# Attention chunks of a streaming encoder layer: probabilities padded to two whole key blocks, keys held in 128-row buffers with zeros in the other half

**Profile.** One profiled execution on the slowest core, in us unless ns is written; L12 is line 12 of the kernel. 1 busy time (PEld: TensorE's weight loads), 2 busy tenths in 40 slices (PEclk: granted clock), 3 DMA queues, 4 the chain that ended last, 5 costly groups with the idle time before them and its releaser, 6 DMA issues.

```text
span 5200.0 us, 87802 instructions; the slowest of 8 cores (5177.9 to 5200.0 us)
## 1 busy us (share of the span) xinstructions
PE 4992.1 (96%) x26064; PEld 2307.2 (44%) x26064; DVE 2990.7 (58%) x4737; ACT 1868.4 (36%) x3601; POOL 966.7 (19%) x1169
## 2 busy tenths in 40 slices
PE   7789999999999999999999999999999999999989
PEld 3334444444444444444444444444444444444434
DVE  2455456565565656556565565655656565565654
ACT  1234323343342434424344243443424334242421
POOL 1323112121211112112121111212211121121210
PEclk9898899999999999999999999999999999999999
DMA  9999665544545555444644545545445544545433
GB/s 166 191 229 212 161 194 154 182 150 148 181 144 175 153 177 158 140 161 136 200 152 156 178 118 184 165 145 182 147 167 152 186 153 144 185 144 175 131 126 105
DMA packets 299376, 846.02 MB, mean 163 GB/s; under 512 B 34896, under 2 KB 55696, under 8 KB 298928
## 3 DMA queue, kind: packets, MB, share of 16 engines
q1 hardware_dynamic: 255888, 755.72, 44.0%
q0 software_dynamic: 43040, 84.68, 10.9%
HBM read 847.93 MB, written 77.09 MB: 178 GB/s over the span
## 4 chain that ended last, share of the span: by engine, by line
PE 82%; DVE 5%; issue 4%; DMA 4%; ACT 3%; POOL 1%; DVEq 0%; ACTq 0%; SPq 0%; POOLq 0%
PE ps_all L713 21%; PE ps_all L688 21%; PE ps_all L693 20%; PE ps_all L739 6%; PE ps_all L843 4%; PE ps_all L822 4%; DMA ringB<-w_big 2%; PE ps_all L727 1%; PE ps_all L791 1%; ACT rt L980 1%; PE ps_all L851 1%; DMA small_bf<-ringS 1%; PE ps_all L803 1%; DVE h L1109 1%; DVE sm L1151 1%
## 5 line engine op out<-in xcount | busy, mean ns | idle before, releaser
L713 PE MATMUL ps_all<-ringB,hid 128*128 128x512 bf16 x5632 | 1266.8, 383 | 36.1 <-DMA ringB<-w_big 36.1
L713 PEld LDWEIGHTS ps_all<-ringB,hid 128*128 128x128 bf16 x5632 | 545.4, 99 | 698.1 <-issue 85.2
L1070 DVE SCALAR_TENSOR_TENSOR ft<-ft,ps_all 128x512 f32<-128x512 f32 x704 | 482.3, 685 | 596.8 <-ACT ft L875 594.7
L875 ACT ACTIVATE ft<-ps_all 128x512 f32<-128x512 f32 x704 | 420.9, 598 | 975.2 <-PE ps_all L688 971.4
L693 PE MATMUL ps_all<-hf,ringB 128*128 128x512 bf16 x2816 | 678.9, 385 | 21.1 <-DVE ft L1070 20.9
L688 PE MATMUL ps_all<-xh,ringB 128*128 128x512 bf16 x2816 | 669.4, 381 | 24.1 <-DMA ringB<-w_big 24.1
L693 PE MATMUL ps_all<-xh,ringB 128*128 128x512 bf16 x2816 | 666.2, 379 | 19.7 <-DVE ft L1070 19.7
L688 PE MATMUL ps_all<-hf,ringB 128*128 128x512 bf16 x2816 | 683.8, 387 | 0.0
L1046 DVE SCALAR_TENSOR_TENSOR h<-h,ps_all 128x512 f32<-128x512 f32 x384 | 263.5, 686 | 707.9 <-PE ps_all L713 630.6
L1073 DVE TENSOR_TENSOR hid<-ft,ps_all 128x512 bf16<-128x512 f32 x704 | 484.3, 688 | 185.5 <-PE ps_all L693 141.5
L693 PEld LDWEIGHTS ps_all<-hf,ringB 128*128 128x128 bf16 x2816 | 277.5, 99 | 368.8 <-issue 66.0
(11 more groups left out here) (161 smaller groups left out, 4786.0 us busy)
## 6 DMA issues: line engine op xcount, KB each, us to landing
ringB<-big_bf SPq DMA_DIRECT2D x923, 512.0 KB, 4.1
ringS<-small_bf SPq DMA_DIRECT2D x512, 256.0 KB, 4.2
ringB<-w_big POOLq DMA_DIRECT2D x101, 512.0 KB, 19.2
h<-x SPq DMA_DIRECT2D x64, 512.0 KB, 5.6
big_bf<-ringB SPq DMA_DIRECT2D x64, 512.0 KB, 16.4
y<-h SPq DMA_DIRECT2D x64, 512.0 KB, 6.3
xh<-xt POOLq DMA_DIRECT2D x15, 1024.0 KB, 11.4
ringB<-big_bf SPq DMA_DIRECT2D x57, 256.0 KB, 4.6
```

Of the source, the lines that this page charges most:

```text
L713: op = pe.matmul(o, hd[:, f, s * 128:s * 128 + nt], big_slot(e)[:, (f % 4) * 512:(f % 4 + 1) * 512], start=f == 0, stop=f == NF - 1)
L875: act.activation(o, psum[i % NBANK_B][:, 0:width(t)], AF.Tanh, scale=0.5).then_inc(S["FUt"], 1)
L1070: dve.scalar_tensor_tensor(f, f, 1.0, go, ALU.add, ALU.mult).then_inc(S["evac"], 1)
```

**Timings so far.**

| what | value |
|---|---|
| time, the undisturbed one of two executions | 5202.62 us |
| profiled execution: its time | 5201.73 us |
| its span on the slowest core (core 5) | 5200.0 us |
| spans of all cores | 5177.9 to 5200.0 us |
| granted TensorE clock, mean of each core | 0.981 to 0.987 |
| busy: TensorE / VectorE / ScalarE / GpSimd | 96% / 58% / 36% / 19% |
| chain that ended last: TensorE / VectorE / DMA / ScalarE / GpSimd | 82% / 5% / 4% / 3% / 1% |
| L780 scores, 64x192 (mean of one) | x504, 249 ns |
| L791 transposes, 128x128 out / 64 rows out | x512, 221 ns / x512, 227 ns |
| L803 values, 128 rows in / 64 rows in | x254, 298 ns / x254, 295 ns |
| L993 copy out of PSUM, 128x512 | x256, 584 ns (median) |
| L1362 GpSimd, keys into kT, 128x512 | x16, 1491 ns |

**Reference program.**

```python
def _sink_attention(q, kb, vb, sinks, valid):
    s = jnp.einsum('bncvgd,bnkvd->bnvgck', q, kb).astype(jnp.float32) * (HEAD_DIM ** -0.5)
    if valid is not None:
        s = jnp.where(valid[None, :, None, None, None, :], s, NEG_INF)
    sink = sinks.astype(jnp.float32).reshape(N_KV_HEADS, GROUP)[None, None, :, :, None, None]
    m = jnp.maximum(jnp.max(s, axis=-1, keepdims=True), sink)
    pr = jnp.exp(s - m)
    denom = jnp.sum(pr, axis=-1, keepdims=True) + jnp.exp(sink - m)
    w = (pr / denom).astype(vb.dtype)
    return jnp.einsum('bnvgck,bnkvd->bncvgd', w, vb)

def _layer(x, p, pos, k_past, v_past, conv_prev, h_prev, prm):
    h = _layer_norm(ALPHA * x + 0.5 * _swiglu(x, ...), prm['ln1_g'], prm['ln1_b'])
    z = h @ prm['w_in']
    q, k = _rope(...), _rope(...)
    attn = _sink_attention over chunks; hs = _rglru(...)
    mix = jnp.concatenate([attn, lru], axis=-1) @ prm['w_out']
    h = _layer_norm(ALPHA * h + mix, prm['ln2_g'], prm['ln2_b'])
    h = _layer_norm(ALPHA * h + 0.5 * _swiglu(h, ...), prm['ln3_g'], prm['ln3_b'])
    y = h + jax.nn.sigmoid(h @ prm['w_ple_gate']) * (p @ prm['w_ple'])
```

**Change tried.** The keys of kv head 0 stand in rows 0 to 63 of one buffer and those of kv head 1 in rows 64 to 127 of another, with zeros in the other half of each; one product of 128 rows and 2x192 columns gives both kv heads of a pair. The probabilities lie in a padded buffer with 64 zero columns on either side of the 192, so that every chunk is two whole key blocks of 128; PT makes eight transposes of 128x128, PC is one copy of 128x1024, and PV takes 128 rows each time. GpSimd writes the keys in two halves of 64 partitions and clears the zeros once at the start; the sample's keys, queries and values move into a buffer of its hidden units, and its cache is loaded later (step SK).

```diff
-    kT = sb("kT", [128, 128 + TILE], BF16)
+    kT = sb("kT", [128, 2, 128 + TILE], BF16)
-    Pn = sb("Pn", [128, 4, 192], BF16)
+    Pn = sb("Pn", [128, 4 * 256 + 64], BF16)
...
+    def halves(t, c):
+        return (1,) if t == 0 and c < 2 else (0, 1)
+
+    def pn_half(c, i, half):
+        at = i * 256 + half * 128 + (64 if c % 2 == 0 else 0)
+        return Pn[:, at:at + 128]
...
                 for pr in range(2):
-                    for kv in range(2):
-                        r0 = kv * 64
-                        op = pe.matmul(psum[bb[kv]][:, pr * 192 + lo:(pr + 1) * 192],
-                                       q[r0:r0 + 64, pr, :],
-                                       kk_[r0:r0 + 64, c * 64 + lo:c * 64 + 192], start=True, stop=True)
+                    op = pe.matmul(psum[bb[pr]][:, 0:384].rearrange("p (v k) -> p v k", v=2)[:, :, lo:192],
+                                   q[:, pr, :], kk_[:, :, c * 64 + lo:c * 64 + 192], start=True, stop=True)
...
-                for blk, r0, col, nk in blocks(t, c):
+                if plan.ordinal[st] == 0:
+                    pe.wait_ge(S["ready_pool"], 1)
+                for half in halves(t, c):
                     for i in range(4):
-                        off = (0 if nk == 128 else 512) + i * 128
-                        op = pe.transpose(psum_bf[b][r0:r0 + nk, off:off + 128], Pn[:, i, col:col + nk], ident[:, :])
+                        off = half * 512 + i * 128
+                        op = pe.transpose(psum_bf[b][:, off:off + 128], pn_half(c, i, half), ident[:, :])
...
-                two = blocks(t, c)
-                for n_, (blk, r0, col, nk) in enumerate(two):
+                two = halves(t, c)
+                for half in two:
                     for kv in range(2):
-                        off = (0 if nk == 128 else 512) + kv * 256
+                        off = half * 512 + kv * 256
                         op = pe.matmul(psum[b][kv * 64:(kv + 1) * 64, 0:256],
-                                       vv[r0:r0 + nk, blk, kv * 64:(kv + 1) * 64],
-                                       PTs[r0:r0 + nk, off:off + 256], start=n_ == 0, stop=n_ == len(two) - 1)
+                                       vv[:, c // 2 + half, kv * 64:(kv + 1) * 64],
+                                       PTs[:, off:off + 256], start=half == two[0], stop=half == 1)
...
-                for blk, r0, col, nk in blocks(t, c):
-                    off = 0 if nk == 128 else 512
-                    op = act.copy(PTs[r0:r0 + nk, off:off + 512], psum_bf[b][r0:r0 + nk, off:off + 512])
-                    if (blk, r0, col, nk) != blocks(t, c)[-1]:
-                        op.then_inc(S["act_mid"], 1)
-                op.then_inc(S["PC"], 1)
+                off = halves(t, c)[0] * 512
+                act.copy(PTs[:, off:1024], psum_bf[b][:, off:1024]).then_inc(S["PC"], 1)
...
-                    pool.tensor_tensor((kTs if t == SMP else kT)[:, 128:128 + T], rt[:, 0, 0:T], rt[:, 1, 0:T],
+                    pool.wait_ge(S["pool_mid"], mid[0])
+                    after_mid(pool.tensor_tensor(to[0:64, 0, 128:128 + T], rt[0:64, 0, 0:T], rt[0:64, 1, 0:T], ALU.add))
+                    pool.tensor_tensor(to[64:128, 1, 128:128 + T], rt[64:128, 0, 0:T], rt[64:128, 1, 0:T],
                                        ALU.add).then_inc(S["RP"], 1)
...
-                pool.tensor_copy(kT[:, 0:128], kT[:, TILE:TILE + 128]).then_inc(S["pool_mid"], 1)
+                pool.tensor_copy(kT[:, :, 0:128], kT[:, :, TILE:TILE + 128]).then_inc(S["pool_mid"], 1)
```

More of the change, by code:

```diff
@@ L233, in place @@
         self.pre[PERIOD * (self.fat[1] - 1) - 5].append(("SL",))
+        self.pre[self.down_slot(self.fat[1], 1, 7) + 1].append(("SK",))
     def number(self):
@@ L490, in build @@
     qT = sb("qT", [128, 4, TILE], BF16)
-    qTs = sb("qTs", [128, 4, TS], BF16)
-    kT = sb("kT", [128, 128 + TILE], BF16)
-    kTs = sb("kTs", [128, 128 + TS], BF16)
+    kT = sb("kT", [128, 2, 128 + TILE], BF16)
     Vb = sb("Vb", [128, 5, 128], BF16)
-    Vs = sb("Vs", [128, 2, 128], BF16)
     xb = [sb("xb%d" % i, [128, 4 + TILE]) for i in range(2)]
@@ L502, in build @@
     lruTs = sb("lruTs", [128, 4, TS], BF16)
+    ftS = lruTs[:, :, :].rearrange("p a b -> p (a b)").bitcast(F32).rearrange("p (a b) -> p a b", a=2)
     rt = sb("rt", [128, 2, TILE])
-    Pn = sb("Pn", [128, 4, 192], BF16)
+    Pn = sb("Pn", [128, 4 * 256 + 64], BF16)
     PTs = sb("PTs", [128, 1024], BF16)
@@ L509, in build @@
     ft = [sb("ft%d" % i, [128, TILE]) for i in range(2)]
-    ftS = sb("ftS", [128, 2, TS])
     lp = [sb("lp%d" % i, [128, D], BF16) for i in range(2)]
@@ L538, in build @@
     mhalf = sb("mhalf", [128, 1])
-    kfin = Pn[:, :, :].rearrange("p a b -> p (a b)")[:, 0:256].bitcast(F32)
+    kfin = PTs[:, 0:256].bitcast(F32)
     kfinS = hidS[:, 0:2, :].rearrange("p a b -> p (a b)").bitcast(F32)
     vfinS = hidS[0:TS, 2:6, :].rearrange("p a b -> p (a b)").bitcast(F32)
-    vfin = Vs[:, :, :].rearrange("p a b -> p (a b)").bitcast(F32)
+    vfin = lruTs[:, :, :].rearrange("p a b -> p (a b)").bitcast(F32)
+    kTs = hidS[:, 6:12, :].rearrange("p a b -> p (a b)").rearrange("p (v k) -> p v k", v=2)
+    qTs = hidS[:, 12:16, :]
+    Vs = hidS[:, 16:20, :].rearrange("p a b -> p (a b)").rearrange("p (a b) -> p a b", a=2)
     P = rt[:, :, :].rearrange("p a b -> p (a b)")[:, 0:768].rearrange("p (i k) -> p i k", i=4)
@@ L552, in build @@
                  "PC", "OC", "PA", "evac", "LNs", "LNn", "R", "SM", "SN", "CV", "GB", "GC", "GGb", "GGd", "OR", "PD",
-                 "LNr", "LNm", "LNx", "LNq", "RP", "CAR", "CC", "LM", "HC", "dve_mid", "pool_mid", "act_mid", "ready_dve", "ready_act",
+                 "LNr", "LNm", "LNx", "LNq", "RP", "CAR", "SK", "CC", "LM", "HC", "dve_mid", "pool_mid", "act_mid", "ready_dve", "ready_act",
                  "ready_pool"):
@@ L770, in pe_program @@
                 if t == SMP:
-                    pe.wait_ge(d_cache, 16 * 2)
+                    pe.wait_ge(d_cache, 16 * 3)
                 elif t > 0:
@@ L906, in act_program @@
                 if t == SMP:
+                    act.wait_ge(S["SK"], 1)
                     op = act.copy(Vs[0:nt, 1, :], psum[b][0:nt, 0:128])
@@ L979, in act_program @@
                 for i in range(4):
-                    act.activation(P[:, i, lo:192], psum[bb[i // 2]][:, (i % 2) * 192 + lo:(i % 2 + 1) * 192], AF.Exp,
+                    act.activation(P[:, i, lo:192], psum[bb[i % 2]][:, (i // 2) * 192 + lo:(i // 2 + 1) * 192], AF.Exp,
                                    bias=m[:, 4 + i:5 + i], scale=0.125,
@@ L990, in act_program @@
                     act.wait_ge(S["PV"], n)
-                for blk, r0, col, nk in blocks(t, c):
-                    off = 0 if nk == 128 else 512
-                    op = act.copy(PTs[r0:r0 + nk, off:off + 512], psum_bf[b][r0:r0 + nk, off:off + 512])
-                    if (blk, r0, col, nk) != blocks(t, c)[-1]:
-                        op.then_inc(S["act_mid"], 1)
-                op.then_inc(S["PC"], 1)
+                if t == LAST and c == 0:
+                    act.wait_ge(d_kfin, 16)
+                off = halves(t, c)[0] * 512
+                act.copy(PTs[:, off:1024], psum_bf[b][:, off:1024]).then_inc(S["PC"], 1)
             elif k == "OC":
@@ L1151, in dve_program @@
                 after_mid(dve.tensor_reduce(
-                    m[:, 0:4].rearrange("p (b r) -> p b r", b=2),
+                    m[:, 0:4].rearrange("p (v b) -> p b v", b=2),
                     psum_all[:, bb[0]:bb[0] + 2, 0:384].rearrange("p b (r k) -> p b r k", r=2)[:, :, :, lo:192],
@@ L1166, in dve_program @@
                     dve.wait_ge(S["PT"], n)
-                if t == LAST and c == 0:
-                    dve.wait_ge(d_kfin, 16)
-                dve.tensor_tensor(Pn[:, :, lo:192], P[:, :, lo:192],
+                dve.tensor_tensor(Pn[:, 0:1024].rearrange("p (i k) -> p i k", i=4)[:, :, 64 + lo:256], P[:, :, lo:192],
                                   m[:, 0:4].unsqueeze(2).broadcast_to([128, 4, 192 - lo]),
@@ L1322, in pool_program @@
         pool.memset(car[:, :, :], 0.0)
+        pool.memset(kT[:, :, :], 0.0)
+        pool.memset(Pn[:, 0:1024].rearrange("p (i k) -> p i k", i=4)[:, :, 0:64], 0.0)
+        pool.memset(Pn[:, 1024:1088], 0.0)
         pool.memset(hcar[:, :], 0.0).then_inc(S["ready_pool"], 1)
@@ L1361, in pool_program @@
                         pool.wait_ge(S["CAR"], N("CAR", t - 1))
-                    pool.tensor_tensor((kTs if t == SMP else kT)[:, 128:128 + T], rt[:, 0, 0:T], rt[:, 1, 0:T],
+                    if t == SMP:
+                        pool.wait_ge(S["SK"], 1)
+                    to = kTs if t == SMP else kT
+                    pool.wait_ge(S["pool_mid"], mid[0])
+                    after_mid(pool.tensor_tensor(to[0:64, 0, 128:128 + T], rt[0:64, 0, 0:T], rt[0:64, 1, 0:T], ALU.add))
+                    pool.tensor_tensor(to[64:128, 1, 128:128 + T], rt[64:128, 0, 0:T], rt[64:128, 1, 0:T],
```

(11 more changed lines are left out.)

**After the run.** Run time stayed within half a per cent, down by 0.42%.

The changed kernel takes 5181.55 us (median of 27 runs) and its undisturbed runs lie around 5179 us, against around 5203 us for the kernel before. The ratio of the two is 0.9958, with a 95% interval of 0.994 to 0.9976: about 22 us less, where 38 us less were forecast. Some executions of either kernel had one half of the chip at a lower granted clock, and where this text speaks of undisturbed runs they are left out: all eight cores of an undisturbed run show 0.979 or more (with all 26 runs in, the median of the kernel before is 5510.68 us).

A forecast was written before the change was run, and what follows sets the result against it. TensorE, 96% busy and 82% of the chain of waits, was taken as the bound. Savings in transposes, scores and values, 0.27 to 0.38 us a chunk over 129 chunks, gave 35 to 49 us: 5165 us, range 5140 to 5200 us.

The forecast's parts named there:

- The forecast of 0.20 us saved a chunk: Eight transposes on TensorE: all become whole, so the array no longer drains for shape changes; about 0.20 us saved per chunk.
- The forecast gave 0.03 us, or 0.14 us: Values on TensorE: row changes in between go, 0.03 us saved per chunk, or 0.14 us if kv heads run side by side.
- 0.04 us a chunk was forecast as saved: Scores on TensorE: the overlap of row halves and both drains are lost, 0.37 us against 0.32 us, about 0.04 us saved.
- two changes of shape for every chunk: Scores on TensorE: entering the half-row shape costs 0.10 us and leaving it about 0.11 us.
- the 35 to 49 us of the forecast: TensorE's summed saving: 0.27 to 0.38 us a chunk over 129 chunks.
- both engines are idle most of the time, neither is in the sum: ScalarE's copy becomes one instruction instead of two, GpSimd's keys cost about 1.5 us more per tile; neither was counted.
- Some of the gain returns as waits: TensorE reaches its weights and evictions earlier, so part of the saving becomes waits; no size given.
- the forecast's strongest way to the other side: Products with zeros and padded passes make the array busier; granted clock falls from 0.98 by under one hundredth, about 5235 us.

**Why the prediction was right or wrong.**

The forecast was 38 us less, and 22 us less were measured (0.9958, 0.994 to 0.9976). The direction and the work saved on TensorE were right; what became of it was not. **What was measured is a gain of 35 us from whole transposes and values (and the single copy between them), of which GpSimd's second key write takes back 10 to 13 us.** With these transposes and values alone, scores and key write as before, the kernel took 5179.3 us against 5214.4 us on the same chip; with nothing but the key write split in two it took 5224.8 us. The two together give 25 us; the whole change measured 22 to 24 us by undisturbed medians (5208.9 to 5187.1 us beside the kernel with one write, and around 5203 to 5179 us in the first measurement).

**The main cause of the gain is the change of shape that is gone inside transposes and values.** Before, the fourth transpose of eight was followed by the fifth after 149 ns and the eighth by the next step after 152 ns, where two transposes of the same whole shape lie 56 ns apart, and the sixth came 80 ns after the fifth; afterwards all eight are 56 ns apart. The forecast of 0.20 us saved a chunk was measured as 0.213 us, 27.5 us in all. The Trainium skill's page "TensorEngine Tiling (Array Packing)", under Key Properties, says that a change of tiling mode drains the TensorE; the trace agrees, with some 95 ns for each change.

**The values saved 0.117 us a chunk, 15.1 us in all.** The forecast gave 0.03 us, or 0.14 us if the two kv heads run side by side. They do: the second of a pair starts 3 ns behind the first, the distance from pair to pair fell from 227 to 130 ns, and that from the last pair to the next step from 226 to 205 ns.

**The scores take more of TensorE's time, where 0.04 us a chunk was forecast as saved.** The forecast counted two changes of shape for every chunk, taken from one instance that stood behind whole-array passes. In 96 of 129 chunks the scores stand right behind the values, which are in a 64-column shape before and after, so one change is paid there in either kernel. What is left is the lost overlap of the two halves of rows against one change: 271 ns became 335 ns. Over the kernel that is 4.7 us of TensorE's time lost where 5 us were forecast as saved. In the kernel's time neither shows: with whole transposes and values and one key write, whole-array scores gave 5178.6 us and the old ones 5179.3 us; with the old transposes and values and the split write they gave 5221.3 us and 5224.8 us. Still the sum for TensorE, 38 us, is inside the 35 to 49 us of the forecast, as the errors in its terms cancelled in part.

**The step that failed is "both engines are idle most of the time, neither is in the sum", said of GpSimd's second key write and of ScalarE's copy.** GpSimd is indeed busy only 19% of the span. But its second write of 1.5 us falls on the last of VectorE's three convolution steps and stretches it from 0.75 to 1.57 us (the three from 4.09 to 4.92 us), and an eviction stands behind them that TensorE needs 0.7 us earlier than it comes, in 12 of 16 tiles. With the changed kernel's keys written by one operation of 128 partitions the time fell by a further 12.7 us on the same chip (5187.1 to 5174.4 us), and with nothing but the write split in the kernel before, the 4.91 us and the stall appeared and the median rose by 10.4 us. That is the largest part of the 16 us that are missing. The Trainium skill's page "SBUF — State Buffer", under Who interferes with whom, says that a VectorE instruction with two SBUF inputs contends with a GpSimd instruction that reads SBUF; the convolution step has two (xb and xc), and the trace agrees: the step takes 1.57 us beside a GpSimd operation that reads rt and 0.75 us without one, with the same 0.10 us of wait ahead of it. ScalarE's copy was rightly left out: one of 128x1024 takes 1015 ns instead of two of 588 and 580 ns, and its step stands in no wait that moved.

**"Some of the gain returns as waits" was named and not sized.** It is the next part. The three places in a tile where TensorE already waited for VectorE before (about 0.16, 1.27 and 0.53 us) wait longer once TensorE comes sooner: 0.36, 1.56 and 0.69 to 0.75 us, some 0.7 us a tile or 10 us in all. They do so with the split write gone too (2.7 us a tile against 2.0 us). At the start of the run, where TensorE waits for weights that are still being cast, up to 4 us more went into such waits (54.9 to 58.3 us in all); single profiles scatter there by as much.

The sum on cores 0 to 3 of the two profiles: 38 us saved; 18.3 us back in the waits inside the feed-forward units (some 8.4 us in the stall of the split write and 10 us in the three older ones), and 3.4 us to the weights, leave 16 us. TensorE's waits ahead of the transposes of the norms fell by 3.4 us beside that, which gives 20 us. The mean spans of these cores differ by 18.4 us, and the ratio says 22 us with some 9 us of uncertainty either way. So the traces place 8.4 us of what the split write costs; the 2 to 4 us more by which the times of its kernels differ are not placed. The clock, which was the forecast's strongest way to the other side, had no part: the mean of cores 0 to 3 was 0.985 before and 0.984 after, and the kernel did not get slower.

**What to carry to other kernels.**

Count changes of array shape along the actual order of TensorE's work, not from one instance: here a step whose neighbour was already in another shape saved nothing on TensorE by becoming whole, and gave up the overlap of its halves. An operation added on an engine that is mostly idle can still stretch what another engine does at that moment; look at what the other engines do in that very slot, and at which eviction stands behind them. When TensorE becomes quicker in a slot where it already waited for an eviction, take that wait to grow before counting the gain.

**What the hardware showed that was not expected.**

- A change of array shape costs 93 to 96 ns where a whole-array pass or transpose stands on one side of it: 149 ns into the 64-column transposes and 152 ns out of them against 56 ns between whole ones, and 309 to 312 ns against 216 ns from a 512-column pass into values or scores.
- Two products of 64 rows, or of 64 columns, in different halves of the array start 3 ns apart and run side by side: a pair of 256-column products takes 130 ns to the next pair, where 512 columns in one whole-array pass take 216 ns.
- GpSimd takes as long for 64 partitions as for 128: 1.42 and 1.53 us for each 64x512 write against 1.48 us for one of 128x512. Splitting it by partitions doubles its cost.
- A VectorE step on 128x512 elements with both inputs in SBUF took 0.75 us alone and 1.57 us (medians) when it started while a GpSimd write of the keys was running, and it ended 0.55 us after that operation (547 to 554 ns in all 119 such cases on cores 0 to 3 of the changed kernel).
